# Indexer scores: two of eight heads weighted and added on GpSimd instead of VectorE

**Trace summary.** The page is one execution under the profiler, slowest core; times in us unless marked ns, Lnnn a source line. Parts: engine busy times, 40 slices in busy tenths (PEclk is TensorE's granted clock), DMA queues, the critical chain, the costliest instruction groups (busy, mean ns, idle before and its releaser), DMA issues. The chain is left out here.

```text
span 989.7 us, 15917 instructions; the slowest of 8 cores (38.3 to 989.7 us)
## 1 busy us (share of the span) xinstructions
PE 893.8 (90%) x5750; PEld 502.7 (51%) x5750; DVE 661.9 (67%) x1413; ACT 487.9 (49%) x942; POOL 323.6 (33%) x495
## 2 busy tenths in 40 slices
PE   2988978999899999996899999999999998999996
PEld 1653433444455555554566665654445554544463
DVE  3666998677798787876699888762366564334531
ACT  4645875886133333423766666552243433566311
POOL 1543433742244444332612222110233422323310
PEclk9999989999999999998799999999999999999999
DMA  6423322341100000102722332231454434442021
GB/s 211 127 60 97 96 64 86 128 150 64 32 12 22 11 22 12 64 1 69 246 66 89 119 124 81 72 108 46 154 187 155 137 105 148 172 165 85 1 66 57
DMA packets 47875, 91.86 MB, mean 93 GB/s; under 512 B 8608, under 2 KB 21152, under 8 KB 45600
## 3 DMA queue, kind: packets, MB, share of 16 engines
q1 hardware_dynamic: 47216, 90.48, 27.7%
q10 hardware_dynamic: 560, 0.15, 0.1%
HBM read 74.02 MB, written 16.52 MB: 91 GB/s over the span
## 5 line engine op out<-in xcount | busy, mean ns | idle before, releaser
L438 PE MATMUL PS<-W,H 128*128 128x512 f16 (+1 forms) x2256 | 494.4, 375 | 11.9 <-DVE U L2778 3.3
L438 PEld LDWEIGHTS PS<-W,H 128*128 128x128 f16 x2256 | 218.3, 99 | 246.1 <-issue 5.7
L1275 DVE TENSOR_SCALAR_CACHE_REDUCE KIT<-SC,cand,rank 128x384 bf16<-128x384 f32 (+1 forms) x124 | 107.8, 869 | 3.1
L1942 PE MATMUL PS<-W,H 128*128 128x512 f16 x384 | 88.5, 384 | 3.1 <-PEq L893 1.7
L424 POOL TENSOR_SCALAR U<-U,cols 128x512 f32<-128x512 f32 (+1 forms) x48 | 38.8, 808 | 151.5 <-ACT W L410 151.0
L410 ACT ACTIVATE W<-U,cols 128x512 f16<-128x512 f32 (+1 forms) x104 | 70.7, 704 | 2.3 <-DMA U<-w_chunks 2.3
L3283 ACT ACTIVATE U<-PS 128x512 f16<-128x512 f32 (+3 forms) x96 | 46.3, 487 | 51.4 <-PE PS L3453 51.2
L1198 ACT ACTIVATE KIT<-SC,st 128x896 bf16<-128x896 f32 (+3 forms) x62 | 67.6, 1090 | 5.5 <-POOL st L1209 3.5
L3404 DVE SCALAR_TENSOR_TENSOR U<-PS,U 128x512 f16<-128x512 f32 (+3 forms) x96 | 52.6, 550 | 23.2 <-ACT U L3283 22.9
L426 POOL TENSOR_TENSOR W<-U,W 128x512 f16<-128x512 f32 x48 | 65.1, 1357 | 4.0
L1942 PEld LDWEIGHTS PS<-W,H 128*128 128x128 f16 x384 | 37.3, 99 | 47.7 <-issue 5.2
(11 more groups left out here) (320 smaller groups left out, 1379.8 us busy)
## 6 DMA issues: line engine op xcount, KB each, us to landing
U<-w_chunks SPq DMA_DIRECT2D x104, 256.0 KB, 3.1
W<-w_chunks SPq DMA_DIRECT2D x16, 1024.0 KB, 7.5
U<-x_prompt SPq DMA_DIRECT2D x16, 512.0 KB, 4.9
p_spill<-U SPq DMA_DIRECT2D x8, 512.0 KB, 4.8
h_spill<-U SPq DMA_DIRECT2D x8, 512.0 KB, 2.6
U<-h_spill SPq DMA_DIRECT2D x8, 512.0 KB, 4.4
KIT<-p_spill SPq DMA_DIRECT2D x8, 512.0 KB, 5.4
U<-w_kvi SPq DMA_DIRECT2D x16, 164.0 KB, 4.5
```

The lines of the kernel that those rows point to most:

```text
L438: last = nc.tensor.matmul(b.ap[0:r, 0:w], H16[:, x, k, here], slot[:, y, k, 0:w], start=k == 0 and x + y == 0, stop=k == KT - 1 and x == 1)
L1275: nc.vector.tensor_scalar(MARKS[:, 0:length(t)], tile_scores(j), cand[:, j:j + 1].bitcast(f32), rank[:, j:j + 1], ALU.is_ge, ALU.add, accu ...
L1942: last = nc.tensor.matmul(b.ap, H16[:, x, k, here], slot[:, y, k, :], start=starts and k == ks[0] and x + y == 0, stop=stops and k == ks[- ...
```

**Starting point.**

| what | value |
|---|---|
| time, median of 3 | 988.64 us (987.36 to 989.04) |
| profiled execution | 991.04 us |
| its span, core 3 (the slowest) | 989.7 us |
| core 0, with the same searched tiles | 982.0 us |
| busy, core 3: TensorE / VectorE / ScalarE / GpSimd | 90% / 67% / 49% / 33% |
| score stage on core 3, L2290 first and last start | 84.5 to 154.9 us |

**Reference program.**

```python
rel = jax.nn.relu(jnp.einsum('bqhd,bsd->bqhs', qi, k_idx_all).astype(jnp.float32) * IDX_SCALE)
score = jnp.einsum('bqhs,bqh->bqs', rel, wi.astype(jnp.float32) * IDX_HEAD_SCALE)
score = jnp.where(admissible[None], score, -jnp.inf)
_, idx = lax.top_k(score, k_sel)
```

**Modification.** Heads 1 and 4 of each tile go another way (on all cores but that of the sampled stream). ScalarE rectifies them into two buffers of their own, `SUMS`, once VectorE has taken in the sum of the tile before. GpSimd multiplies each with its weight in place, and after head 4 adds the two. VectorE leaves these heads out, and after head 7 adds GpSimd's sum to the scores in one `tensor_tensor`. The ring `REL` then carries six heads per tile. GpSimd's splitting of weights is now spread over the turns in its program, so that its order with the heads is fixed.

```diff
+            BY_POOL = () if sampled else (1, 4)
+            SUMS = [U[:, 8704 + 1024 * j:9728 + 1024 * j] for j in range(2)]
...
-                    for n in range(n_pieces):
-                        low_pool(pool, n)
+                    for i, t in enumerate(searched):
+                        for h in range(turns_of):
+                            for n in share[i, h]:
+                                low_pool(pool, n)
+                            if h in BY_POOL:
+                                j, b = BY_POOL.index(h), use["rel", i, h, 0]
+                                part = SUMS[j][:, 0:length(t)]
+                                pool.wait_ge(b.freed, b.n + 1)
+                                nc.gpsimd.tensor_scalar(part, part, wi[:, place[t], h:h + 1], None, ALU.mult).then_inc(S("rot"), 1)
+                            if BY_POOL and h == BY_POOL[1]:
+                                whole, part = (x[:, 0:length(t)] for x in SUMS)
+                                pool.wait_ge(S("rot"), 3 * i + 2)
+                                nc.gpsimd.tensor_tensor(whole, whole, part, ALU.add).then_inc(S("rot"), 1)
...
-                                if n >= 3:
-                                    act.wait_ge(S("scored"), n - 2)
-                                nc.scalar.activation(REL[n % 3][:, 0:w], b.ap[:, 0:w], ACT.Relu, scale=HD ** -0.5 / I_SCALE ** 2).then_inc(b.freed, 1)
+                                if h in BY_POOL:
+                                    dst = SUMS[BY_POOL.index(h)]
+                                    if i:
+                                        act.wait_ge(S("scored"), summed[i - 1])
+                                else:
+                                    n = nth_rel["rel", i, h, c]
+                                    dst = REL[n % 3]
+                                    if n >= 3:
+                                        act.wait_ge(S("scored"), scored_at[n - 3])
+                                nc.scalar.activation(dst[:, 0:w], b.ap[:, 0:w], ACT.Relu, scale=HD ** -0.5 / I_SCALE ** 2).then_inc(b.freed, 1)
...
-                            for c, (a, w) in enumerate(spans(length(t), 1024)):
+                            for c, (a, w) in enumerate(spans(length(t), 1024) if h not in BY_POOL else ()):
...
-                            dve.wait_ge(S("scored"), nth_rel["rel", i, turns_of - 1, 0] + 1)
+                            dve.wait_ge(S("scored"), scored_at[nth_rel["rel", i, turns_of - 1, 0]])
+                            dve.wait_ge(S("rot"), 3 * i + 3)
+                            nc.vector.tensor_tensor(score, score, SUMS[0][:, 0:length(t)], ALU.add).then_inc(S("scored"), 1)
+                            dve.wait_ge(S("scored"), summed[i])
```

More of the change, by code:

```diff
@@ L2169, in program @@
                     use["iqT", i + 1] = rT.next()
-            nth_rel = {key: n for n, key in enumerate(k for k in use if k[0] == "rel")}
+            BY_POOL = () if sampled else (1, 4)
+            SUMS = [U[:, 8704 + 1024 * j:9728 + 1024 * j] for j in range(2)]
+            nth_rel, scored, scored_at = {}, 0, []
+            summed = {}
+            for key in [k for k in use if k[0] == "rel" and k[2] not in BY_POOL]:
+                nth_rel[key] = len(scored_at)
+                scored += 1
+                scored_at.append(scored)
+                if BY_POOL and key[2] == turns_of - 1:
+                    scored += 1
+                    summed[key[1]] = scored
+            before_head = lambda h: max(x for x in range(h) if x not in BY_POOL)
             begun = NA > 0 and n_own > 2 and not sampled
@@ L2241, in _ @@
                             for c, (a, w) in enumerate(spans(length(t), 1024)):
-                                b, n = use["rel", i, h, c], nth_rel["rel", i, h, c]
+                                b = use["rel", i, h, c]
                                 act.wait_ge(b.filled, b.n + 1)
-                                if n >= 3:
-                                    act.wait_ge(S("scored"), n - 2)
-                                nc.scalar.activation(REL[n % 3][:, 0:w], b.ap[:, 0:w], ACT.Relu, scale=HD ** -0.5 / I_SCALE ** 2).then_inc(b.freed, 1)
+                                if h in BY_POOL:
[8 more added lines that the diff above has]
+                                nc.scalar.activation(dst[:, 0:w], b.ap[:, 0:w], ACT.Relu, scale=HD ** -0.5 / I_SCALE ** 2).then_inc(b.freed, 1)
                         if i + 1 < NS:
@@ L2288, in _ @@
                                 else:
-                                    dve.wait_ge(S("scored"), nth_rel["rel", i, h - 1, c] + 1)
+                                    dve.wait_ge(S("scored"), scored_at[nth_rel["rel", i, before_head(h), c]])
                                     nc.vector.scalar_tensor_tensor(score, REL[n % 3][:, 0:w], head_weight, score, ALU.mult, ALU.add).then_inc(S("scored"), 1)
@@ L2353, in _ @@
                             b = use["sum", c]
-                            pe.wait_ge(S("scored"), nth_rel["rel", 0, turns_of - 1, c] + 1)
+                            pe.wait_ge(S("scored"), scored_at[nth_rel["rel", 0, turns_of - 1, c]])
                             pe.wait_ge(b.freed, b.n)
```

**Outcome.** Slower: a run takes 0.74% more time than it did.

The changed kernel took 996.9 us, median of 5 (996.0 to 997.77), against 989.04 us for the kernel before: a ratio of 1.0074, 95% interval 1.0055 to 1.0094. By the ratio it is slower by about 7.3 us, and the forecast of 991.0 us (986.0 to 996.0) is missed by its size, not by its side. The change acts alike on the two longest cores; in the profiled executions core 3 went from 989.7 to 994.7 us and core 0 from 982.0 to 988.1 us.

What follows compares the result with a forecast made beforehand. The prediction took VectorE to bound layer 0's score stage: 7.2 us less work plus 10 us of slowdown by GpSimd, about 3 us longer, with some tenths for new waits, giving 991.0 us, range 986.0 to 996.0.

Steps and rivals of the forecast that it cites:

- The new waits: In layer 0's score stage, head 1 waiting for the tile before and VectorE for the sum add some tenths of us.
- VectorE sets the pace of the stage: In layer 0's score stage on core 3, VectorE, busy 63.25 of 67 us, decides when the next stage starts.
- VectorE's own list becomes 7.2 us shorter: In the score stage, twelve weighted passes go (14.4 us) and six plain additions come (7.2 us).
- GpSimd gets 23 us more work: In the score stage, twelve multiplications (13.3 us) and six additions (9.7 us) fit into GpSimd's idle time.
- Each microsecond of GpSimd work costs VectorE 0.45 us, 10 us in all: In the score stage, 23 us of added GpSimd work slows VectorE at 0.45 us per microsecond, 10 us.
- The pair of rows from which the prediction read 0.8 us per microsecond: A 512-column VectorE pass took 0.74 us with GpSimd idle, 1.46 us with 0.91 us under a GpSimd addition.
- So the stage is 3 us longer and the kernel 991.0 us: Layer 0's score stage grows by -7.2 + 10, about 3 us, and the shift passes through to the end.
- The other side, a slowdown of 0.3 us per microsecond of GpSimd work and a stage 3 us shorter: Score stage: slowdown at most 0.3, ScalarE runs ahead, stage ends 3 us earlier, 985.5 us; chance of over 0.2% faster 0.24.

**Why the prediction had the side right and the size wrong.**

**The kernel was slower because GpSimd's added work slowed VectorE by more than VectorE was relieved: 14.2 us against 8.4 us in layer 0's score stage.** With the added GpSimd work taken out and all else kept, VectorE was busy 60.49 us in the stage instead of 74.69 us (68.89 us in the kernel before); with that same work put into the old kernel, where nobody waits for it, the time rose from 989.98 to 1001.47 us. The new waits are not the cause: VectorE's idle time in the stage was 4.7 us before and 4.4 us after.

- *VectorE sets the pace of the stage.* Right, for both kernels: it was busy 68.89 of 73.55 us before and 74.69 of 79.10 us after, and the next stage began 3.7 us later in the profiled execution of the changed kernel.
- *VectorE's own list becomes 7.2 us shorter.* About right: 8.4 us, from 68.89 to 60.49 us, when GpSimd did nothing for the scores.
- *GpSimd gets 23 us more work.* Wrong: it was 29.5 us of weightings and 12.2 us of additions, 41.7 us. I priced the weightings like the scaling in the splitting of weights, which is a multiplication followed by adding 0.0. The change's is a multiplication with no second operation, and written in the splitting's form it fell from 29.5 to 15.9 us. GpSimd had 73.55 - 30.82 = 42.7 us of idle time in the stage and was then busy 71.88 of 79.10 us. It did not become the limit: at 60.01 us of GpSimd work, with the weightings in the splitting's form, the stage was as long (79.26 us).
- *Each microsecond of GpSimd work costs VectorE 0.45 us, 10 us in all.* This is the term that failed: it was 14.2 us. It was mis-sized, and its unit was wrong. The forecast took the rate from the weighted passes alone; 6.2 of the 14.2 us fell on VectorE's splittings of weights, which had lost nothing in the kernel before (0.743 us each). When the weightings were made almost twice as fast, VectorE was as busy as before (75.55 against 74.69 us) and the kernel as slow (997.51 us). Per microsecond of GpSimd time, additions cost VectorE 5.7 / 12.2 = 0.47 us and the slow weightings 5.1 / 29.5 = 0.17 us, each measured by leaving the one of them out; per column that GpSimd reads (8448 each), both cost 0.6 to 0.7 ns, and together 14.2 us / 16896 = 0.84 ns. The columns read are the better measure, though not a law: the same load cost 10.8 us in the old kernel.
- *The new waits add some tenths.* Not seen: VectorE's idle time in the stage was 4.7 us before and 4.4 us after.
- *So the stage is 3 us longer and the kernel 991.0 us.* The stage became 5.55 us longer, 14.2 - 8.4 = 5.8 us of VectorE's busy time, and the kernel 7.3 us slower. The two or so microseconds between are open. The stage is known from one profiled execution of each kernel, and a part in which nothing was changed, from the next stage's start to the layer-1 projections, took between 668 and 673 us in the seven profiled executions.
- *The other side, a slowdown of 0.3 us per microsecond of GpSimd work and a stage 3 us shorter.* The rate came out there, 14.2 us over 44.1 us of GpSimd time (71.88 - 27.77), 0.32. But it came over nearly twice the GpSimd time that I had put in, and a stage 3.3 us shorter was measured only when GpSimd did nothing for the scores at all.

The mechanism behind it shows in single rows. VectorE's splitting of a weight piece, 0.74 us otherwise, took 2.85 us where it began under a GpSimd addition of 2.86 us, and ended 0.56 us after it. The pair of rows from which the prediction read 0.8 us per microsecond has the same form: its pass ended at 97.03 us, 0.55 us after GpSimd's addition at 96.48 us.

The Trainium skill, "SBUF — State Buffer", section "Who interferes with whom", says that a VectorE instruction with two SBUF inputs contends with a GpSimd instruction that reads SBUF, because its second input comes through the shared read interface, and it calls the shared ports an exclusive lock. For the additions this trace agrees: the held splitting finished 0.56 us after the addition did. The trace of the kernel whose weightings have a second operation agrees for them too: each of the 12 VectorE instructions with two SBUF operands that began well under one ended 0.40 to 1.07 us after it.

For the weightings as the change has them it is no block up to their recorded end. In the last tile of the changed kernel two of them are recorded as busy from 145.48 to 152.7 us, and under them VectorE ran a splitting in 0.74 us and passes in 1.95, 1.27, 1.95 and 1.28 us, where 1.28 us is the undisturbed length: two of the passes were held, by 0.67 us each, and the rest not at all. The measurement decides: held for a part of the weighting, not for all of it.

That part did not shrink when the weighting got shorter. A pass over 768 keys, begun 0.55 us after a weighting's start, took 1.47 us under a weighting of 2.51 us and 1.47 us under one of 1.21 us. Undisturbed it took 1.00 us. By these numbers the hold ended, as an estimate, 1.0 us after the weighting's start in either form. Pairs over 384 and 640 keys show the same, 0.94 us and 1.23 us in either kernel. This is why the faster form gave nothing back.

The instructions that grew most read two operands from SBUF: the passes over the scores the rectified head and the score, the splittings a weight piece and its high half. The query's low half, which reads one of its two operands from PSUM, kept its 0.69 us in every kernel here. But one operand in SBUF is no safe sign: the first pass of each tile, a plain multiplication of one SBUF operand, rose from 3.9 us before to 4.4 us, and took 3.6 us with no GpSimd work for the scores.

**What to carry to other kernels.**

Before work is moved from VectorE to GpSimd, ask not whether GpSimd has idle time but what both will read from SBUF at once: here 16896 columns read by GpSimd cost VectorE 14.2 us to save it 8.4 us. Price the slowdown from the rows of the very operation and form that is moved, and look also at instructions that the change does not touch: the splittings of weights paid 6.2 us of it (9.7 us without GpSimd's score work, 15.9 us with it). And ask what bounds the stage once the engine is relieved: without GpSimd's added work the stage was 3.3 us shorter for 8.4 us less VectorE work, for VectorE then waited for ScalarE.

**What the runs showed of the hardware that I had not expected.**

- GpSimd's multiplication of a float32 tile with a scalar per partition took 2.47 us on average over these six tile widths (704 columns on average) when no second operation was given, and 1.33 us with a second operation that adds 0.0. Both were measured beside VectorE's passes; how long either takes alone is not shown.
- Making a GpSimd instruction that runs beside VectorE 1.9 times as fast gave VectorE nothing back (75.55 against 74.69 us busy): its shorter run held VectorE's passes as much as the longer one (1.47 us for the same pass under either).
- A held pass ends at a fixed time after the instruction that held it. A pass over 1024 columns, 1.28 us undisturbed, that began 0.87 or 1.47 us after a multiplication with a second operation ended 1.07 us after it both times; one begun 1.09 us after an addition ended 1.08 us after it.
- A longer gap on TensorE showed at the start of the next stage. TensorE stood idle for 5.42 us there in the changed kernel and 2.46 us in the kernel before; its first 24 matmuls then took 6.92 instead of 5.34 us. The granted clock was 0.59 over the 4 us from 165.0 us on, a mixture of the two levels, 1.2 and 2.4 GHz, where it was 1.00 in the kernel before over the 4 us from 161.3 us on. It cost nothing in the end: in the kernel before TensorE waited for VectorE a little later, 1.16 and 1.60 us, in the changed one 1.19 us, and the shift at the third projection was 3.55 us again, less than the 3.7 us at the start. The row has the granted clock of core 3 (the third number from the end) over the stage's first 4 us in the changed kernel:

```profile
165.00:169.00 4.00, 3.96 (x12) 1.47 (x13) 1.99 (x5) 1.88 (x4) 2.01 (x2) 0.59 0.66 211
```
